# A different order for the LayerNorm stage and the last gates in a fused RG-LRU and convolution layer

## The chip, the cores and the metric

The kernel runs on one core of a Trainium2 chip. The metric is the time of one execution on the device, in microseconds, as the median of several runs. All matrix work is fp32 built from pairs of reduced-precision parts, so TensorE (PE in the profile) is the busiest engine.

## The reference

One layer over 1024 prompt tokens with 16 learned tokens ahead of them, and over 32 tokens of a second stream that has its own state:

```
xn = rms_norm(x, pre_g);  u = xn @ w_in                       # 1024 -> 5 sections of 1024
xr, gr, v, g, gc = split(u)
xr = causal_dwconv(xr, width 4)
r, i = sigmoid(block_diag(xr, w_a)), sigmoid(block_diag(xr, w_x))
a = exp(-8 r softplus(-lam));  b = sqrt(1 - a^2) * (i * xr)
h_t = a_t h_(t-1) + b_t;       y_r = h * silu(gr)
v = causal_dwconv(v * sigmoid(g), width 31)
v = silu(layer_norm(v, lg, lb))                                 # mean and variance over channels
y_c = (v @ w_pw2 + b2) * silu(gc)
y = concat(y_r, y_c) @ w_out;  out = x + rms_norm(y, post_g)
```

The states of both convolutions and of the recurrence are outputs too.

## The kernel before, in words

Channels lie on the 128 partitions, tokens along the free dimension. A section of 1024 columns is eight tiles of 128 channels; one tile of one section is three *chunks* of 352 to 358 tokens. A product is three matmuls, high times high, high times low and low times high (`product`, L702 to L704), and a chunk is eight of them, so 24 matmuls. ScalarE (ACT) makes the high part of each weight tile (`w_hi_part`, L1030). GpSimd (POOL, L583) or, late in the program, VectorE (DVE, L1477) makes the low part. The weights come by DMAs of the SP queue, which wait for the low part of the tile that held the buffer before.

Each engine has one program whose order is written out by hand; an instruction waits for semaphores, and what stands behind it on its engine waits with it. The program has these stages.

*Start.* SP loads tiles of x. ACT takes the sum of squares (L1041) and the root, DVE the reciprocal and then the normalised tile (L1488), which also multiplies by `pre_norm_g`; that vector is spread over all partitions by two matmuls of ones against `g_row` (L809). PE transposes each tile, ACT and DVE split it in two parts.

*Loop over channel tiles 0 to 6.* PE does the five sections and the gates of the recurrence, DVE the 31 taps of the long convolution.

*Last tile (c = 7) and LayerNorm.* PE does section gr of tile 6, then x, gc and gr of tile 7. Between the chunks of x stands the mean over channels, a matmul of the summed channels against a matrix of 1/1024 (L854). DVE subtracts it from the eight tiles of `conv_out` (L1684, `centred`). ACT squares the eight (L1294, `squared`), into five buffers; so the squares of k = 4, 6 and 7 wait for sums made by POOL (L685, `sq_paired`). DVE adds what is left (L1690, `sq_added`). PE multiplies that sum by the matrix of 1/1024 (L873, the variance matmuls, into banks 2 to 4). ACT takes Ln and then Exp (L1315, L1318) to get the reciprocal root. Then for each k DVE multiplies (`normed`, L1699), ACT applies Silu (`normed_silu`, L1335) and takes the high part (`normed_high`, L1344), DVE the low part (`normed_low`, L1704). The high and low parts of k >= 1 lie where `act_hi` and `act_lo` were, so they wait for the last chunk of gr. `last_silu(j)` (L1329) reads the three chunks of gr out of PSUM; one of them lies in a bank that the second pointwise tile uses. Tile 6's part of the recurrence (`root`, `b_part`, `scan`) and tile 7's input copy (`rg_input`) are also on ACT and DVE in this stage.

*Pointwise projection.* Tiles e = 0 and 1 are done together, k by k as `v_lo` allows. Then come e = 2 to 7, each 72 matmuls. The three chunks of the last gates (`last_gates(j)`) stand after e = 1, in e = 3 and in e = 4; chunk j needs ACT to have read chunk j - 1 out of the same two banks (`gates_read`). ACT reads them in `gates_chunk` (L1170), then `decay` and `root`; DVE does `ix_part`, `q_part`, `b_part`, `scan`. `pw_out(k)` (L1731) on DVE takes the result of tile k out of one of two sets of banks, so tile e waits for `pw_out(e - 2)`.

*Output projection*, eight tiles with the norm and the residual.

Of the kernel before, what the change touches and what calls it, by code (L numbers as in the profile page):

```python
# [27 lines left out]
ACT = mybir.ActivationFunctionType  # L28
# [3 lines left out]
KT = D // P  # L32
# [88 lines left out]
N_PW = N_IN  # L121
# [21 lines left out]
def build(nc, x_prompt, x_sample, state_rg_h, state_rg_conv, state_cv_conv, meta_tokens, pre_norm_g,  # L143
# [128 lines left out]
    with ctx:  # L272
# [143 lines left out]
        def _(sp):  # L416
            def load_x(t):
                for row, src, r0, n in x_tiles[t]:
                    if t >= 4:
                        sp.wait_ge(x_normed, t - 3)  # L420
                    sp.dma_start(x_in[row:row + n, t % 4, :], src[r0:r0 + n, :]).then_inc(x_loaded[t % 4], 16)
# [10 lines left out]
                sp.sem_inc(sp_steps, 1)  # L432

            load_x(0)
            for t in range(1, 3):
                load_x(t)
            load_w(0, w_in_cols("g", 0))
# [261 lines left out]
        def _(pe):  # L699
# [6 lines left out]
            def chunk(s, j, bank=None, between={}):  # L706

                bank = BANK[s][j] if bank is None else bank
                c0, n = (META + j * OCH, OCH) if s in ("gr", "gc") else XCH[j]
                w = WSLOT[s]  # L710
                for k in range(KT):
                    mm = product(ps[:, bank, 0:n], WHI[w][:, k], WLO[w][:, k],
                                 act_hi[:, k, c0:c0 + n], act_lo[:, k, c0:c0 + n], k == 0, k == KT - 1)
                    if k in between:
                        turn_x(between[k])
                mm.then_inc(proj, 1)
# [147 lines left out]
            pe.wait_ge(centred, KT)  # L864
            chunk("gc", 2, LAST_BANK["gc"][2])

            pe.wait_ge(w_los, N_IN)
            pe.wait_ge(gc_read, 2 * KT - 1)
            chunk("gr", 0, LAST_BANK["gr"][0])
            pe.wait_ge(x_read, 3 * KT)  # L870
            pe.wait_ge(sq_added, len(SQ_DVE))
            for j in range(3):
                pe.matmul(ps[:, VAR_BANK + j, 0:C_CH], mean_w[:, :], sqs[:, 0, j * C_CH:(j + 1) * C_CH],  # L873
                          start=True, stop=True).then_inc(sq_used, 1)
            for j in range(1, 3):
                chunk("gr", j, LAST_BANK["gr"][j])


# [27 lines left out]
            for e in range(2, KT):  # L906
                if e == KT - 1:
                    pe.wait_ge(gates_read, 6 * KT)
                    pe.wait_ge(cv_saved, 2 * KT)
                    pe.wait_ge(rg_saved, 2 * KT)  # L910
                    pe.wait_ge(h_saved, 2 * KT)
                    for k in range(KT):
                        mm = pe.transpose(ps[0:NOUT, k // 4, k % 4 * P:(k % 4 + 1) * P],
                                          states[:, k, :], ident[:, :])
                    mm.then_inc(st_turned, 1)
                pe.wait_ge(late_los, LATE_PW + e + 1)
                pe.wait_ge(yc, e - 1)
                for k in range(KT):
                    for j in range(3):
                        mm = pw_product(e, k, j)  # L920
                    if e in (3, 4) and k == 2:
                        last_gates(e - 2)
                mm.then_inc(pw, 1)


# [95 lines left out]
        def _(act):  # L1021
# [7 lines left out]
            def w_hi_part(slot, stage):  # L1029
                A(WHI[slot], wstage[:, stage], ACT.Copy).then_inc(w_his, 1)  # L1030

            act.dma_start(g_row[0:1, :], pre_norm_g).then_inc(g_loaded, 16)
            act.preload_act_table(ACT.Sqrt)
            act.wait_ge(consts, 6)

# [98 lines left out]
                act.wait_ge(q_done, c + 1)  # L1134
                A(rc[:, :], rc[:, :], ACT.Sqrt, scale=0.25).then_inc(root_done, 1)

            def rg_input_pair(c, n, banks):

                act.wait_ge(proj, n + 2)
                A(rg_in[:, RPAD:RPAD + 716].rearrange("p (j n) -> p j n", j=2),  # L1140
                  ps[:, banks[0]:banks[0] + 2, 0:358], ACT.Copy).then_inc(x_read, 1)

            def rg_input_end(c, b, n, fst, banks):

                act.wait_ge(proj, n + 3)
                A(rg_in[:, RPAD + 716:RPAD + META + SEQ], ps[:, banks[2], 0:324], ACT.Copy).then_inc(x_read, 1)
                A(rg_in[:, R_SAMPLE_IN:R_SAMPLE_IN + DEC], ps[:, banks[2], 324:356], ACT.Copy).then_inc(x_read, 1)
                act.wait_ge(st_read, c + 1)
                act.wait_ge(x_read, 3 * c + 3)
                if not fst:  # L1150
                    act.wait_ge(ix_done, c)
                A(rg_x[:, :], rg_in[:, 0:R_LEN], ACT.Identity, scale=par_rg[:, b, P_RW:P_RW + 1],
                  bias=par_rg[:, b, P_RB:P_RB + 1]).then_inc(rtap0, 1)
# [52 lines left out]
            def tile(i, c0, fst=False, last=False):  # L1206
# [27 lines left out]
                if not fst:  # L1234
# [1 line left out]
                    act.preload_act_table(ACT.Silu)  # L1236
                    silu_gr(n + 6, BANK["gr"], c - 1)
                    silu_gr_end(n + 6, BANK["gr"][2])
                rg_input_pair(c, n + 9, BANK["x"])
                rg_input_end(c, b, n + 9, fst, BANK["x"])  # L1240
                hi_of(i, c0, W_NEXT_G, WSLOT["gr" if last else "g"], n + 12)
                act.wait_ge(proj, n + 13)
                if not fst:
# [39 lines left out]
            act.wait_ge(proj, n + 3)  # L1283
            w_hi_part(WSLOT["gr"], 1)
            rg_setup(c, 1, False, True)
            rg_input_pair(c, n + 3, LAST_BANK["x"])
            root(c - 1)

            def centred_square(k):

                act.wait_ge(centred, k + 1)
                if k in (4, 6, 7):
                    act.wait_ge(sq_paired, {4: 1, 6: 2, 7: 3}[k])
                A(sqs[:, SQ_SLOT[k], :], conv_out[:, k, :], ACT.Square).then_inc(squared, 1)  # L1294

            for k in range(3):
                centred_square(k)
            rg_input_end(c, 1, n + 3, False, LAST_BANK["x"])
            for k in range(3, KT):
                centred_square(k)  # L1300
            act.preload_act_table(ACT.Silu)
            act.wait_ge(proj, n + 8)
            act.wait_ge(sgc_out, 16 * c)
            silu_pair(silu_gc[:, 0:2 * OCH], LAST_BANK["gc"][0], gc_read)
            act.wait_ge(w_loaded[0], 16 * 21)
            w_hi_part(0, 0)
            act.wait_ge(proj, n + 9)
            silu_chunk(silu_gc[:, 2 * OCH:TO], LAST_BANK["gc"][2], gc_read)
            act.wait_ge(w_loaded[1], 16 * 21)
            w_hi_part(1, 1)  # L1310
            act.preload_act_table_set("natural_log_exp_and_others")

            for j in range(3):
# [3 lines left out]
            act.wait_ge(ln_rstd, 3)  # L1317
            A(rstd_b[:, :], rstd_b[:, :], ACT.Exp, scale=-0.5).then_inc(ln_rstd, 1)  # L1318
            act.preload_act_table(ACT.Silu)

            def pw_weight(e):
                act.wait_ge(w_loaded[e % 2], 16 * (21 + e // 2))
# [23 lines left out]

            normed_silu(0)
            normed_high(0)
            last_silu(0)
            normed_silu(1)  # L1350
            last_silu(1)
            last_silu(2)
            normed_high(1)
            for k in range(2, KT):
                normed_silu(k)
                normed_high(k)
            pw_weight(2)
            act.wait_ge(pw, 1)
            pw_weight(3)
# [1 line left out]
            pw_weight(4)  # L1361
            act.wait_ge(h_done, 2 * c)
            act.wait_ge(b_done, c)
            gates_chunk(c, 1, 0, TAIL_GATE_BANK)
            for j in (1, 2):
                act.wait_ge(pw, j + 2)
                pw_weight(j + 4)
                gates_chunk(c, 1, j, TAIL_GATE_BANK)
            decay(c, 1, False)
            root(c)  # L1370
            act.wait_ge(pw, KT - 3)
            pw_weight(KT - 1)


            act.wait_ge(st_turned, 1)
# [95 lines left out]
        def _(dve):  # L1471
# [210 lines left out]
            for k in range(KT):  # L1682
                t = conv_out[:, k, :].rearrange("p (j n) -> p j n", j=3)
                TT(t, t, ps[:, MEAN_BANK:MEAN_BANK + 3, 0:C_CH], ALU.subtract).then_inc(centred, 1)  # L1684
            for n, (p, q, squares) in enumerate(SQ_DVE):
                dve.wait_ge(squared, squares)
                dve.wait_ge(sq_added, n)
                if n == 1:
                    dve.wait_ge(sq_paired, len(SQ_POOL))
                TT(sqs[:, p, :], sqs[:, p, :], sqs[:, q, :], ALU.add).then_inc(sq_added, 1)  # L1690
            b_part(c - 1)
            scan(c - 1, 0)
            save_h(c - 1)
            w_lo_part(0, 0, N_PW + 1)
            w_lo_part(1, 1, N_PW + 2)
            dve.wait_ge(ln_rstd, 4)

            def normed(k):
# [5 lines left out]
                TT(lo[:, 0:SEQ], conv_out[:, k, 0:SEQ], hi[:, 0:SEQ], ALU.subtract).then_inc(v_lo, 1)  # L1704
                TT(lo[:, SEQ:TO], conv_out[:, k, C_SAMPLE:C_LEN], hi[:, SEQ:TO], ALU.subtract).then_inc(v_lo, 1)  # L1705

            for k in range(2):
                normed(k)
            normed_low(0)
            for k in range(2, 4):  # L1710
                normed(k)
            for k in range(1, KT):
                normed_low(k)
                if k + 3 < KT:
                    normed(k + 3)
                if 2 <= k <= 4:
                    rtap(c, 1, k - 1)
                elif k == 5:
                    dve.wait_ge(rtaps, 3 * c + 3)
                    dve.tensor_copy(rg_xh[:, :], rg_x[:, :]).then_inc(rgxh, 1)  # L1720
                elif k == 6:
                    gate_low(c)
# [19 lines left out]
            w_lo_part(0, 1, N_PW + 4)  # L1742
            pw_out(1)
            w_lo_part(1, 0, N_PW + 5)
            for k in range(2, KT - 1):
                pw_out(k)
                if k < KT - 3:
                    w_lo_part((k + 3) % 3, (k + 1) % 2, N_PW + k + 4)
                if k == 3:
                    ix_part(c)  # L1750
                    q_part(c)
                    b_part(c)
                    scan(c, 1)
                    save_h(c)
            w_lo_part(0, 0, N_OUT + 1)
            yc_low(0)
            pw_out(KT - 1)
# [101 lines left out]
```

## Time and profile before

| | |
|---|---|
| runs | 838.72, 838.86, 840.0 us; median 838.86 |
| profiled execution | 840.0 us, of which the span of the trace is 837.9 |
| PE busy | 812.0 us, 97% of the span |
| DVE, ACT, POOL busy | 602.7, 330.4, 219.5 us |
| granted TensorE clock, mean | 0.991 of full |

A busy share says how long an engine worked, not whether its work was in the way. Here PE is busy nearly all the time. What matters is the list of stretches in which it is not, and the ones in which its clock was lower.

### The profile page before, as it was taken

What the parts mean: (1) busy time and instruction counts of PE and PEld (TensorE: products, weight loads), DVE (VectorE), ACT (ScalarE), POOL (GpSimd) and SP (SyncE); (2) the same over time, 40 slices, a digit from 0 to 9 for tenths busy, and PEclk for the clock granted to TensorE, in tenths of its full rate; (3) what the DMA queues carried; (4) which work ended last, traced back from release to release, by engine and by line L of the source; (5) the groups of instructions that cost most, each with busy time, mean ns of one, the idle gap of its engine ahead of it and who ended that gap; (6) DMA issues with size and microseconds to landing.
All of it is one profiled execution on the core that took longest, in us unless ns stands there. A gap on an engine that the chain in (4) does not pass through costs nothing. (4 is left out here: it accounts for less than half of the span.)

```text
span 837.9 us, 12146 instructions
## 1 busy us (share of the span) xinstructions
PE 812.0 (97%) x4964; PEld 800.2 (96%) x4964; DVE 602.7 (72%) x580; ACT 330.4 (39%) x478; POOL 219.5 (26%) x135
## 2 busy tenths in 40 slices
PE   6999999999999999999999998999999999999996
PEld 4999999999999899999999997889999999999996
DVE  5579999999999999979979998962428322212225
ACT  7522362362362352362362477921417212211221
POOL 4244432433433424433443514010110000000000
PEclk8999999999999999999999999999999999999999
DMA  8411211211211121211211300432191111011047
GB/s 263 88 52 51 76 52 52 83 44 51 76 50 51 65 61 51 79 47 51 72 54 51 102 25 1 154 98 68 66 335 38 51 52 51 25 50 50 25 136 278
DMA packets 78706, 65.44 MB, mean 78 GB/s; under 512 B 2556, under 2 KB 71804, under 8 KB 78675
## 3 DMA queue, kind: packets, MB, share of 16 engines
q1 hardware_dynamic: 77776, 63.91, 23.7%
q0 software_dynamic: 896, 1.12, 0.6%
q8 instruction: 19, 0.31, 0.2%
q14 instruction: 13, 0.10, 0.0%
q10 hardware_dynamic: 2, 0.00, 0.0%
HBM read 51.77 MB, written 13.25 MB: 78 GB/s over the span
## 5 line engine op out<-in xcount | busy, mean ns | idle before, releaser
L702 PE MATMUL ps<-act_hi,w_hi 128*128 128x352 f32 (+5 forms) x1320 | 433.2, 328 | 10.5 <-ACT silu_gc L1163 3.2
L704 PE MATMUL ps<-act_hi,w_lo 128*128 128x352 f32 (+5 forms) x1320 | 429.0, 325 | 0.0
L703 PE MATMUL ps<-act_lo,w_hi 128*128 128x352 f32 (+2 forms) x1128 | 367.2, 326 | 0.0
L1556 DVE SCALAR_TENSOR_TENSOR ps<-cv_in,par_cv,ps 128x1086 f32<-128x1086 f32 x232 | 313.7, 1352 | 7.2
L702 PEld LDWEIGHTS ps<-act_hi,w_hi 128*128 128x128 f32 x1320 | 249.4, 189 | 13.7 <-issue 6.2
L704 PEld LDWEIGHTS ps<-act_hi,w_lo 128*128 128x128 f32 x1320 | 249.6, 189 | 0.1
L703 PEld LDWEIGHTS ps<-act_lo,w_hi 128*128 128x128 f32 x1128 | 213.6, 189 | 0.2
L583 POOL TENSOR_TENSOR w_lo<-wstage,w_hi 128x1024 fp32r<-128x1024 f32 x40 | 96.5, 2421 | 115.1 <-ACT w_hi L1030 115.0
L1030 ACT ACTIVATE w_hi<-wstage 128x1024 fp32r<-128x1024 f32 x64 | 66.7, 1053 | 102.2 <-PE ps L704 91.9
L1477 DVE TENSOR_TENSOR w_lo<-wstage,w_hi 128x1024 fp32r<-128x1024 f32 x24 | 32.4, 1353 | 65.7 <-ACT w_hi L1030 65.7
L702 PE MATMUL ps<-act_lo,w_hi 128*128 128x416 f32 (+2 forms) x192 | 63.4, 330 | 0.0
L703 PE MATMUL ps<-yc_lo,w_hi 128*128 128x416 f32 (+2 forms) x192 | 62.2, 324 | 0.0
L703 PE MATMUL ps<-yr_lo,w_hi 128*128 128x416 f32 (+2 forms) x192 | 62.0, 323 | 0.0
L704 PE MATMUL ps<-act_lo,w_lo 128*128 128x416 f32 (+2 forms) x192 | 61.9, 323 | 0.0
L610 POOL TENSOR_TENSOR y_rg<-rb,y_rg 128x1024 f32<-128x1024 f32 x8 | 19.2, 2400 | 105.7 <-DVE rb L1608 78.6
L1785 DVE TENSOR_TENSOR ssq<-ssq,ps 128x416 f32<-128x416 f32 (+2 forms) x18 | 9.3, 519 | 45.4 <-ACT ps L1412 45.4
L604 POOL TENSOR_TENSOR rg_xl<-rg_x,rg_xh 128x1080 fp32r<-128x1080 f32 x8 | 21.1, 2635 | 70.1 <-ACT rg_xh L1157 46.1
L589 POOL TENSOR_SCALAR tanh_g<-tanh_g 128x1072 f32<-128x1072 f32 x8 | 23.4, 2930 | 54.6 <-ACT tanh_g L1226 44.1
L702 PEld LDWEIGHTS ps<-act_lo,w_hi 128*128 128x128 f32 x192 | 36.2, 188 | 0.2
L703 PEld LDWEIGHTS ps<-yr_lo,w_hi 128*128 128x128 f32 x192 | 36.2, 188 | 0.1
L703 PEld LDWEIGHTS ps<-yc_lo,w_hi 128*128 128x128 f32 x192 | 36.1, 188 | 0.1
L704 PEld LDWEIGHTS ps<-act_lo,w_lo 128*128 128x128 f32 x192 | 36.1, 188 | 0.1
(181 smaller groups left out, 785.2 us busy)
## 6 DMA issues: line engine op xcount, KB each, us to landing
wstage<-in_w_in SPq DMA_DIRECT2D x40, 512.0 KB, 3.8
wstage<-in_w_out SPq DMA_DIRECT2D x16, 512.0 KB, 3.6
silu_spill<-silu_gc SPq DMA_DIRECT2D x8, 528.0 KB, 2.7
yr_spill<-y_rg SPq DMA_DIRECT2D x8, 528.0 KB, 2.7
silu_l<-silu_spill SPq DMA_DIRECT2D x8, 528.0 KB, 4.5
yr<-yr_spill SPq DMA_DIRECT2D x1, 4224.0 KB, 12.7
wstage<-in_cv_w_pw SPq DMA_DIRECT2D x8, 512.0 KB, 5.1
x_in<-in_x_prompt SPq DMA_DIRECT2D x7, 512.0 KB, 6.5
```

What stands on the lines that cost most here:

```text
L583: TT(WLO[slot], wstage[:, stage], WHI[slot], ALU.subtract).then_inc(w_los, 1)
L589: pool.tensor_scalar(tanh_g[:, :], tanh_g[:, :], 1.0, None, ALU.add).then_inc(one_added, 1)
L604: TT(rg_xl[:, :], rg_x[:, :], rg_xh[:, :], ALU.subtract).then_inc(rgxl, 1)
L610: TT(y_rg[:, 0:SEQ], rb[:, META:META + SEQ], y_rg[:, 0:SEQ], ALU.mult).then_inc(y_done, 1)
L702: pe.matmul(out, wh, xh, start=start, stop=False)
L703: pe.matmul(out, wh, xl, start=False, stop=False)
L704: return pe.matmul(out, wl, xh, start=False, stop=stop)
L1030: A(WHI[slot], wstage[:, stage], ACT.Copy).then_inc(w_his, 1)
L1477: TT(WLO[slot], wstage[:, stage], WHI[slot], ALU.subtract).then_inc(late_los, 1)
L1556: STT(out=acc, in0=src, scalar=w, in1=acc, op0=ALU.mult, op1=ALU.add).then_inc(taps, 1)
L1785: TT(ssq[:, c0:c0 + n], ssq[:, c0:c0 + n], ps[:, 3, 0:n], ALU.add).then_inc(o_ssq, 1)
```

## The change

It moves work and adds or removes none. The load of `g_row` goes from ACT's queue to SP's, behind the two loads of x tile 0. On PE the variance matmuls go ahead of chunk 0 of the last gr, and `last_gates(1)` and `last_gates(2)` both go into e = 2. On ACT the whole of `rg_input`, and a weight split, go ahead of `root(c-1)` and the squares; the Silu table is loaded ahead of the squares; the split of weight tile 1 goes behind Exp; the Silus of k = 1 to 5 go between the three `last_silu`, ahead of the high parts; `gates_chunk` 1 and 2, `decay` and `root` go ahead of the weight splits of e = 5 to 7. On DVE `b_part` goes ahead of the sums of squares, the low part of weight tile 1 behind `normed_low(0)`, all `normed` ahead of `normed_low(1)`, and tile 7's recurrence ahead of `pw_out(2)`.

```diff
@@ sync
             load_x(0)
+            sp.dma_start(g_row[0:1, :], pre_norm_g).then_inc(g_loaded, 16)
             for t in range(1, 3):
                 load_x(t)
@@ tensor
             chunk("gc", 2, LAST_BANK["gc"][2])
-            pe.wait_ge(w_los, N_IN)
-            pe.wait_ge(gc_read, 2 * KT - 1)
-            chunk("gr", 0, LAST_BANK["gr"][0])
             pe.wait_ge(x_read, 3 * KT)
             pe.wait_ge(sq_added, len(SQ_DVE))
             for j in range(3):
                 pe.matmul(ps[:, VAR_BANK + j, 0:C_CH], mean_w[:, :], sqs[:, 0, j * C_CH:(j + 1) * C_CH],
                           start=True, stop=True).then_inc(sq_used, 1)
-            for j in range(1, 3):
+            pe.wait_ge(w_los, N_IN)
+            pe.wait_ge(gc_read, 2 * KT - 1)
+            for j in range(3):
                 chunk("gr", j, LAST_BANK["gr"][j])
...
-                    if e in (3, 4) and k == 2:
-                        last_gates(e - 2)
+                    if e == 2 and k in (2, 5):
+                        last_gates(1 if k == 2 else 2)
@@ scalar
-            act.dma_start(g_row[0:1, :], pre_norm_g).then_inc(g_loaded, 16)
...
-            rg_input_pair(c, n + 3, LAST_BANK["x"])
+            rg_input(c, 1, n + 3, False, LAST_BANK["x"])
+            act.wait_ge(w_loaded[0], 16 * 21)
+            w_hi_part(0, 0)
             root(c - 1)
-            for k in range(3):
-                centred_square(k)
-            rg_input_end(c, 1, n + 3, False, LAST_BANK["x"])
-            for k in range(3, KT):
-                centred_square(k)
             act.preload_act_table(ACT.Silu)
+            for k in range(KT):
+                act.wait_ge(centred, k + 1)
+                if k in (4, 6, 7):
+                    act.wait_ge(sq_paired, {4: 1, 6: 2, 7: 3}[k])
+                A(sqs[:, SQ_SLOT[k], :], conv_out[:, k, :], ACT.Square).then_inc(squared, 1)
             act.wait_ge(proj, n + 8)
             act.wait_ge(sgc_out, 16 * c)
             silu_pair(silu_gc[:, 0:2 * OCH], LAST_BANK["gc"][0], gc_read)
-            act.wait_ge(w_loaded[0], 16 * 21)
-            w_hi_part(0, 0)
             act.wait_ge(proj, n + 9)
             silu_chunk(silu_gc[:, 2 * OCH:TO], LAST_BANK["gc"][2], gc_read)
-            act.wait_ge(w_loaded[1], 16 * 21)
-            w_hi_part(1, 1)
...
             act.preload_act_table(ACT.Silu)
+            act.wait_ge(w_loaded[1], 16 * 21)
+            w_hi_part(1, 1)
...
             normed_high(0)
+            for k in range(1, 4):
+                normed_silu(k)
             last_silu(0)
-            normed_silu(1)
+            normed_silu(4)
             last_silu(1)
+            normed_silu(5)
             last_silu(2)
-            normed_high(1)
-            for k in range(2, KT):
-                normed_silu(k)
+            for k in range(1, KT - 1):
                 normed_high(k)
+                if k < 3:
+                    normed_silu(k + 5)
+            normed_high(KT - 1)
...
-            gates_chunk(c, 1, 0, TAIL_GATE_BANK)
-            for j in (1, 2):
-                act.wait_ge(pw, j + 2)
-                pw_weight(j + 4)
+            for j in range(3):
                 gates_chunk(c, 1, j, TAIL_GATE_BANK)
             decay(c, 1, False)
             root(c)
-            act.wait_ge(pw, KT - 3)
-            pw_weight(KT - 1)
+            for e in range(5, KT):
+                act.wait_ge(pw, e - 2)
+                pw_weight(e)
@@ vector
+            b_part(c - 1)
             for n, (p, q, squares) in enumerate(SQ_DVE):
...
-            b_part(c - 1)
             scan(c - 1, 0)
             save_h(c - 1)
             w_lo_part(0, 0, N_PW + 1)
-            w_lo_part(1, 1, N_PW + 2)
             dve.wait_ge(ln_rstd, 4)
...
-            for k in range(2):
+            for k in range(3):
                 normed(k)
             normed_low(0)
-            for k in range(2, 4):
+            w_lo_part(1, 1, N_PW + 2)
+            for k in range(3, KT):
                 normed(k)
             for k in range(1, KT):
                 normed_low(k)
-                if k + 3 < KT:
-                    normed(k + 3)
...
             w_lo_part(1, 0, N_PW + 5)
+            ix_part(c)
+            q_part(c)
+            b_part(c)
+            scan(c, 1)
+            save_h(c)
             for k in range(2, KT - 1):
                 pw_out(k)
                 if k < KT - 3:
                     w_lo_part((k + 3) % 3, (k + 1) % 2, N_PW + k + 4)
-                if k == 3:
-                    ix_part(c)
-                    q_part(c)
-                    b_part(c)
-                    scan(c, 1)
-                    save_h(c)
```

## Rows read from the trace of the kernel before

**Rows 1.** Waits of PE: who waited for whom, us in total, times, longest
```profile
PE ps L702 <- ACT silu_gc L1163: 3.2, 1, 3.2
...
PE ps L702 <- DVE act_lo L1705: 2.5, 4, 1.1
```

**Rows 2.** Timeline of PE, 499 to 559: start, us, what, idle before
```profile
499.60 0.32 PE L704 MATMUL ps<-act_hi,w_lo 128*128 128x356 f32 x1
...
511.33 0.32 PE L704 MATMUL ps<-act_hi,w_lo 128*128 128x352 f32 x1
514.88 0.63 PE L702 MATMUL ps<-act_hi,w_hi 128*128 128x352 f32 x1 [3.23 <-ACT silu_gc L1163]
...
520.33 1.99 PE L873 MATMUL ps<-sqs,mean_w 128*128 128x362 f32 x6
...
530.47 0.40 PE L702 MATMUL ps<-v_hi,w_hi 128*128 128x352 f32 x1 [0.45 <-DVE v_lo L1705]
...
557.59 0.33 PE L702 MATMUL ps<-rg_xh,gate_h 128*128 128x360 f32 x1
```

**Rows 3.** Stretch: length, busy PE, PEld, DVE, ACT, POOL, granted clock, DMA share, GB/s
```profile
515.00:516.00 1.00, 1.00 (x4) 1.00 (x5) 0.90 (x2) 1.00 (x3) 0.00 (x0) 0.50 0.00 0
```

**Rows 4.** Timeline of ACT, 497 to 529
```profile
497.96 1.11 ACT L1135 ACTIVATE rc<-rc 128x1080 f32<-128x1080 f32 x1 [1.66 <-DVE rc L1635]
...
503.44 1.29 ACT L1152 ACTIVATE rg_x<-rg_in,par_rg 128x1080 f32<-128x1080 f32 x1 [0.37 <-issue]
...
512.69 1.28 ACT L1301 ACT_TABLE_LOAD   x1
...
521.13 1.78 ACT L1315 ACTIVATE sqs<-ps,eps_col 128x362 f32<-128x362 f32 x3 [2.85 <-PE ps L873]
...
526.46 1.30 ACT L1335 ACTIVATE conv_out<-conv_out,par 128x1086 f32<-128x1086 f32 x1 [1.09 <-DVE conv_out L1699]
527.79 1.06 ACT L1344 ACTIVATE v_hi<-conv_out 128x1024 fp32r<-128x1024 f32 x1
...
528.87 0.45 ACT L1329 ACTIVATE y_rg<-ps 128x352 f32<-128x352 f32 x1
```

**Rows 5.** Squares, POOL's sums (ns min/median/max), and DVE's last three sums
```profile
L1294 ACT ACTIVATE sqs<-conv_out x8: 1093/1110/1115, 499.2 to 511.6; 128x1086 f32<-128x1086 f32 x8
...
L685 POOL TENSOR_TENSOR sqs<-sqs x3: 2115/2124/3394, 501.5 to 508.1; 128x1086 f32<-128x1086 f32 x3
...
512.70 4.08 DVE L1690 TENSOR_TENSOR sqs<-sqs 128x1086 f32<-128x1086 f32 x3 [3.62 <-ACT sqs L1294]
```

**Rows 6.** ACT after the pointwise pass: weight of e = 4, first gates
```profile
564.19 1.06 ACT L1030 ACTIVATE w_hi<-wstage 128x1024 fp32r<-128x1024 f32 x1 [6.78 <-DMA wstage<-in_cv_w_pw]
...
565.60 0.55 ACT L1170 ACTIVATE rd<-ps,par_rg 128x360 f32<-128x360 f32 x1
```

**Rows 7.** Tile 7's recurrence: last gate read on ACT, last scan on DVE
```profile
588.20 0.56 ACT L1170 ACTIVATE rd<-ps,par_rg 128x360 f32<-128x360 f32 x1
...
597.64 2.32 DVE L1606 TENSOR_TENSOR_SCAN rb<-ra,rc 128x1040 f32<-128x1040 f32 x1
```

**Rows 8.** Timeline of the start, 0 to 16, all engines
```profile
0.73 0.52 ACTq L1032 DMA_DIRECT2D g_row<-in_pre_norm_g  x1
...
1.21 1.37 SPq L421 DMA_DIRECT2D x_in<-in_x_prompt  x3
...
2.49 3.75 PE L809 MATMUL ps<-g_row,ones 1*128 1x512 f32 x4 [2.49 <-DMA g_row<-in_pre_norm_g]
...
4.96 1.06 ACT L1041 ACTIVATE sq_junk<-x_in 128x1024 f32<-128x1024 f32 x1 [2.39 <-DMA x_in<-in_x_prompt]
...
6.67 1.28 DVE L1488 SCALAR_TENSOR_TENSOR x_norm<-x_in,sums,ps 128x1024 f32<-128x1024 f32 x1
...
8.10 5.36 PE L726 MATMUL ps<-ident,x_norm 128*128 128x128 f32 x24 [1.87 <-DVE x_norm L1488]
...
15.92 0.40 PE L702 MATMUL ps<-act_hi,w_hi 128*128 128x358 f32 x1 [2.46 <-DVE act_lo L1497]
```

More of the change, by code:

```diff
@@ L1135, in root, with rg_input @@
                 A(rc[:, :], rc[:, :], ACT.Sqrt, scale=0.25).then_inc(root_done, 1)
-            def rg_input_pair(c, n, banks):
+            def rg_input(c, b, n, fst, banks=BANK["x"]):
                 act.wait_ge(proj, n + 2)
@@ L1141, in rg_input_pair @@
                   ps[:, banks[0]:banks[0] + 2, 0:358], ACT.Copy).then_inc(x_read, 1)
-            def rg_input_end(c, b, n, fst, banks):
                 act.wait_ge(proj, n + 3)
@@ L1238, in tile @@
                     silu_gr_end(n + 6, BANK["gr"][2])
-                rg_input_pair(c, n + 9, BANK["x"])
-                rg_input_end(c, b, n + 9, fst, BANK["x"])
+                rg_input(c, b, n + 9, fst)
                 hi_of(i, c0, W_NEXT_G, WSLOT["gr" if last else "g"], n + 12)
@@ L1285, in _ @@
             rg_setup(c, 1, False, True)
-            rg_input_pair(c, n + 3, LAST_BANK["x"])
+            rg_input(c, 1, n + 3, False, LAST_BANK["x"])
+            act.wait_ge(w_loaded[0], 16 * 21)
+            w_hi_part(0, 0)
             root(c - 1)
-            def centred_square(k):
+            act.preload_act_table(ACT.Silu)
+            for k in range(KT):
                 act.wait_ge(centred, k + 1)
@@ L1294, in centred_square @@
                 A(sqs[:, SQ_SLOT[k], :], conv_out[:, k, :], ACT.Square).then_inc(squared, 1)
-            for k in range(3):
-                centred_square(k)
-            rg_input_end(c, 1, n + 3, False, LAST_BANK["x"])
-            for k in range(3, KT):
-                centred_square(k)
-            act.preload_act_table(ACT.Silu)
             act.wait_ge(proj, n + 8)
```

## The prediction, made before the changed kernel was run

> **What bounds the kernel now.** I read the busy times first: PE works 812.0 of 837.9 us. So only what stops PE, or slows its clock, makes time. The waits of PE come second. Two of them lie where the change works: 3.2 us for `silu_gc`, and 2.5 us in four waits for `act_lo` [rows 1]. A third of 0.45 us stands at the first pointwise matmul [rows 2]. That is 6.2 us, all that could be won in this stage. The timeline of PE shows the order: chunk gc 2 starts its last matmul at 511.33, gr 0 can't start before 514.88, the variance matmuls come at 520.33, the pointwise pass begins at 530.47 and ends at 557.59 [rows 2]. From gr 0 on the clock was at its lower level for a while (0.50 of full, so 1.2 GHz, between 515 and 516) [rows 3]. Gr 0's 24 matmuls took 520.33 - 514.88 = 5.45 us. The 72 between 499.60 and 511.33 took 11.73, 3.91 a chunk, so the idle time cost another 1.54 us.
>
> **Part A: squares, variance and what follows them.** ACT works in order, so I lay out its new order with old durations. The last chunk of x ends at 499.92 [rows 2]. The two copies of `rg_input` and their hand-over take about 0.9 (estimated from the gap ahead of L1152, whose idle is 0.37, and copies below 0.45), then `rg_x` 1.3 [rows 4]: 502.0. The weight split is a 1024-wide copy of 1.06 [rows 4, 6]: 503.1. Then `root`, which now ran at 497.96 with its table already in place, needs a table load, 1.28, and itself 1.11 [rows 4]: 505.5. Then the Silu table, 1.28: 506.8. Only now does the first square start; before it started at 499.2 [rows 5]. That is the step that decides: three things have gone ahead of the squares on the one engine that makes them, and the start is 7.6 us late.
>
> Part of this comes back, since the squares now find all centred tiles ready. They follow each other at 1.0 (1.11 with overlap) until they wait for POOL's sums. Squares 0 and 1 end at 508.9; POOL's first sum, 2.12 [rows 5], at 511.1; its second at 513.2; square 6 follows the second and square 7 the third. The third took 3.39 before, when a DVE sum of two SBUF operands ran beside it, and the other two 2.12 [rows 5]. The same pair meets again at 513.3, since square 5 ends there and frees DVE's first sum. If DVE starts first, POOL ends at 516.7, square 7 at 517.9 and DVE's three sums, 4.08 [rows 5], at 522.0. If POOL starts first, all is 1.3 earlier: 520.8. I take 522.1, as the same meeting went before, and keep 520.8 for the low end.
>
> The Trainium skill has a rule for this meeting (SBUF — State Buffer, "SBUF: two separate sides"): DVE and GpSimd share a port pair as an exclusive lock, and whichever starts first makes the other wait for the whole instruction. The trace agrees, with 3.39 against 2.12 us. By that rule the sum is 1.3 us lower if POOL starts first.
>
> The variance matmuls used to hide behind gr 0. Now nothing on PE stands between gc 2 and them: PE is idle from 511.65 to 522.1, 10.4 us where it was 3.2. `silu_gc` is no longer waited for, as its table is there and the squares are done by 518. The clock was low after 3.2 us of idle [rows 2, 3] and I take it as low here too, at the same 1.54. Variance and three chunks of gr then end at 522.1 + 1.55 + 1.54 + 11.73 = 536.9. Before, gr ended at 530.0.
>
> Behind it ACT decides again. At the low clock the three variance results come at half pace, so Ln, which ended 2.6 after the first variance matmul (521.13 + 1.78 - 520.33) [rows 2, 4], ends some 4.1 after it, 526.2. Exp (1.1), Silu table (1.28) and the weight split (1.0) bring ACT to 529.6; Silu and high part of k = 0, 2.41 together (526.46 to 528.87) [rows 4], to 532.0. DVE's low part of k = 0 is there at 533.4, so PE has no wait at 536.9; the first 0.45 goes. But then come Silu 1, 2, 3, `last_silu(0)`, Silu 4, `last_silu(1)`, Silu 5, `last_silu(2)`: at 1.2 a Silu and 0.4 a `last_silu`, with Silu 3 held to 535.7 by DVE, which splits weight tile 1 ahead of `normed(3)`. They end at 540.5. Pointwise tile e = 1 writes the bank that `last_silu(2)` reads. PE reaches it at 536.9 + 1.47 = 538.4 and waits 2.1. High part and low part of k = 1 follow, 1.1 + 1.25: 542.8, and PE wants them at 540.5 + 1.47 = 542.0: another 0.8. From k = 2 on ACT needs 2.4 and later 1.2 us for each k, DVE up to 2.5 with a tap, PE 2.93 (18 matmuls): no more waits, so the four for `act_lo` go. The pass ends at 542.8 + 7 x 2.93 = 563.4 against 557.59: **+5.8**. With POOL first it is +4.5. If the clock were not low in the variance matmuls, 1.5 less again.
>
> **Part B: the gates in e = 2.** The first gates start at 557.59 and take about 1.0; three k's of one tile are 27 matmuls, 4.4. PE reaches `last_gates(1)` at 563.0 by the old clock. It needs ACT to have read gates 0. ACT does that behind the weight split of e = 4, which waits for its DMA until 564.19; the second read starts at 565.60 and takes 0.55 [rows 6]: 566.15. In e = 3 that read was long done; now PE waits 566.2 - 563.0 = **3.2**. The idle gap is as long as the one in rows 2 after which the clock fell. If it falls it costs up to 1.5 more, if not 0; I take **0.8**. `last_gates(2)` is 4.4 later and needs a read of 1.1: no wait. From the last gate read to the end of tile 7's scan were 588.20 to 600.2, 12.0 [rows 7]. Now the read is at about 572.6, the scan ends at 584.6 and `pw_out(2)` at 586.1. Tile e = 4 wants it at 558.6 + 3.2 + 2.0 + 2 x 11.7 = 587.2. So DVE's detour is covered with 1.1 to spare; without that cover each us of it is PE's. The weight splits of e = 5 to 7 wait behind it on ACT, with a whole tile of PE, 11.7, to hide them. SP's loads of weights 6 and 7 and the 4 MB load of `yr` move with `pw_out` and the scan, beside busy PE both before and after: 0.
>
> **Part C: `g_row`.** It is issued third on SP, at about 1.67 (between the first and second of the x loads) [rows 8], instead of 0.73. On an empty queue it took 2.49 - 0.73 = 1.76, which would give 3.4. But x tile 0 is in front of it, and that is waited for until 4.96 [rows 8]. If it lands with that tile, about 5.0, the L809 matmuls, 3.75, end at 8.75 instead of 6.24. The first normalised tile, which starts at 6.67, goes to about 8.8, 2.1 later; 0.2 of it I give back at the third tile, whose x lands late. The transposes at 8.10 and the first projection at 15.92 are that chain's next links [rows 8], and PE is never again idle enough to make up for it: **+1.9**. Low end: landed at 3.4, matmuls done at 7.2, +0.5. High end: it shares the engines with x tile 1 and lands a us later, +2.9. The g_row issue takes nothing off ACT's path, as ACT is idle until 4.96.
>
> The Trainium skill (DMA: Bandwidth & Descriptors, "Queues, rings and completion order") says that completion is not first-in, first-out per issuing engine. A small transfer on few rings may thus report ahead of a large one. By that rule the landing could be nearer 3.4 and the term nearer +0.5; no row shows `g_row` on this queue.
>
> **The sum.** 5.8 + 3.2 + 0.8 + 1.9 = 11.7. Against the profiled execution, 840.0 (span 837.9 and 2.1 around it), that is 851.7. The median of the runs is 838.86, 1.1 below that execution, so I forecast 838.9 + 11.7 = **850.6**.
>
> **Rivals.**
> *The small ends.* POOL goes first (4.5), the clock holds after the gates (0), `g_row` lands early (0.5): 4.5 + 3.2 + 0.5 = 8.2, so 847.1; with a clock that holds in the variance matmuls too, 845.6. For it: each is a matter of a fraction of a us. Against: they are three separate things.
> *The large ends.* `g_row` at +2.9, the clock falls at the gates (1.5), and DVE's detour misses e = 4 by 1 us: 5.8 + 3.2 + 1.5 + 2.9 + 1 = 14.4, so 853.3.
> *The cover holds.* The squares end no later than now, since POOL's sums bound them and not their start, and the other two steps hide. Then the variance is ready at 516.8, PE idles 1.9 more, and of the 3.0 of later waits nearly all goes: 838 to 840, no change. Against: the squares are 8 x 1.0 us of work and took 13.5, from 499.2 to 512.7 [rows 4, 5]; so at most 5.5 us of lateness could hide in them, and the start is 7.6 late.
> *The other side: the pointwise feed.* The Silus done ahead keep PE fed through the whole pass, 6.2 is won and the squares are soon enough. It decides at the time of the variance matmuls: the pass ends 41.3 after them, so it is a gain only if they start before 557.6 - 41.3 = 516.3, and pays the 5.1 of B and C only from 511.2 on. Best case 838.9 - 6.2 + 3.2 = 835.9. Against: gc 2 itself ends at 511.65.
>
> **How the numbers follow.** The forecast has 0.72 and its own range is 848.5 to 852.8. The small ends have 0.13, the large ends 0.09, no change 0.03, the gain 0.03. A range of 845.8 to 853.8 leaves out the last two and half of the large ends. This measurement can tell about 0.2%, 1.7 us, from nothing: faster 0.03, same 0.03, slower 0.94.
>
> **What would show it.** PE idle once for 9 to 10.5 us ahead of L873, with the releaser L1690, and no wait for `silu_gc`; the first square near 506.8 plus the shift of the start; half clock right after; a wait of about 2 us at the pointwise pass for `y_rg` L1329; a wait of about 3.2 in e = 2 for `rd` L1170; L809 starting near 5.0. The prediction is wrong if the squares start before 503, if the gates are read before the DMA of e = 4 lands, or if L809 starts before 4.

## The result

The changed kernel takes 852.3 us (median of 4 runs, 850.8 to 855.9) against 839.35 for the kernel before. The ratio is 1.0161, with a 95% interval of 1.0125 to 1.0197. Run again beside the kernel before on one chip it took 852.4 against 838.6, a ratio of 1.0157 (1.0143 to 1.0171). The forecast was 850.6, with a range of 845.8 to 853.8.

| | before | after |
|---|---|---|
| profiled execution, span, us | 840.0, 837.9 | 852.15, 850.0 |
| PE busy, us | 812.0 | 813.0 |
| granted TensorE clock, mean | 0.991 | 0.982 |

PE does the same work. What has grown is the time in which it waits or runs slowly. The waits of PE in the changed kernel (waiter, releaser, us in total, times, longest) answer to [rows 1]:

```profile
PE ps L871 <- DVE sqs L1683: 10.5, 1, 10.5
PE ps L810 <- DMA g_row<-in_pre_norm_g: 4.9, 1, 4.9
PE ps L703 <- DVE act_lo L1489: 3.8, 2, 2.9
PE ps L703 <- POOL rg_xl L605: 3.2, 3, 2.1
PE ps L703 <- ACT rd L1167: 3.1, 1, 3.1
...
PE ps L703 <- ACT y_rg L1319: 1.1, 1, 1.1
PE ps L703 <- DVE act_lo L1696: 0.7, 1, 0.7
```

The 3.2 us for `silu_gc` is gone, and a wait of 10.5 for the sums of squares stands in its place. The pointwise pass waits once for `last_silu` (1.1) and once for a low part (0.7), instead of four times for 2.5 and once for 0.45. There is a new wait of 3.1 for the read of gates 0. At the start PE waits for `g_row` until 4.9 us.

ACT in the changed kernel shows why the sums are late. These are its timeline rows from the last chunk of x to the last square (start, us, what, idle before), which answer to [rows 4, 5]:

```profile
501.29 0.44 ACT L1143 ACTIVATE rg_in<-ps 128x324 f32<-128x324 f32 x1 [4.95 <-PE ps L705]
...
501.90 1.29 ACT L1149 ACTIVATE rg_x<-rg_in,par_rg 128x1080 f32<-128x1080 f32 x1
503.10 1.04 ACT L1031 ACTIVATE w_hi<-wstage 128x1024 fp32r<-128x1024 f32 x1
504.16 1.28 ACT L1135 ACT_TABLE_LOAD   x1
505.45 1.11 ACT L1135 ACTIVATE rc<-rc 128x1080 f32<-128x1080 f32 x1
506.57 1.28 ACT L1286 ACT_TABLE_LOAD   x1
507.87 4.11 ACT L1293 ACTIVATE sqs<-conv_out 128x1086 f32<-128x1086 f32 x4
512.26 3.36 ACT L1293 ACTIVATE sqs<-conv_out 128x1086 f32<-128x1086 f32 x3 [0.28 <-POOL sqs L686]
518.11 1.11 ACT L1293 ACTIVATE sqs<-conv_out 128x1086 f32<-128x1086 f32 x1 [2.49 <-POOL sqs L686]
```

`rg_x`, a weight split, `root` with its table load and the Silu table fill 501.9 to 507.85 with no gap. Only then does the first square start. Before, it started at 499.2 [rows 5]. Of the difference 1.3 us come from what ran earlier: the copy at 501.29 waits for the chunk of x that ended at 499.92 before [rows 2]. The last square waits 2.49 us for POOL's third sum.

On PE the matmuls that answer to [rows 2] are these, at the variance, the first gates and the second gates:

```profile
523.48 1.54 PE L871 MATMUL ps<-sqs,mean_w 128*128 128x362 f32 x2 [10.49 <-DVE sqs L1683]
...
565.11 0.33 PE L703 MATMUL ps<-rg_xh,gate_h 128*128 128x360 f32 x1
...
573.73 0.64 PE L703 MATMUL ps<-rg_xh,gate_h 128*128 128x360 f32 x1 [3.12 <-ACT rd L1167]
```

And the clock, as in [rows 3] (stretch, length, busy time of PE, PEld, DVE, ACT and POOL, granted clock, DMA share, GB/s):

```profile
523.48:529.10 5.62, 5.62 (x13) 4.03 (x14) 5.59 (x5) 2.72 (x4) 3.28 (x2) 0.50 0.00 0
573.70:577.00 3.30, 3.27 (x11) 3.30 (x12) 0.24 (x1) 1.12 (x2) 0.00 (x0) 0.51 0.01 3
```

PE ran at 1.2 GHz for 5.6 us behind the long wait and for 3.3 us behind the wait for the gates. Each costs half its length against 2.4 GHz.

The first gates came at 557.59 before and come at 565.11 now, 7.5 us later: 1.3 from what ran before it (how much of that is `g_row` is taken up below) and 6.2 from the LayerNorm stage. The gates stage then adds 3.1 of waiting and about 1.6 of slow clock. That makes the 12.1 by which the span grew, within 0.2.

### The profile page after: what moved, and what is told of

The parts are those of the page before. It is cut to its first block and busy times, and to the rows that moved or that the text cites. A ratio compares the mean times of both kernels' runs of the same rounds, so it can differ in the third digit from the quotient of the medians.

```text
span 850.0 us, 12146 instructions
## 1 busy us (share of the span) xinstructions
PE 813.0 (96%) x4964; PEld 801.4 (94%) x4964; DVE 602.6 (71%) x580; ACT 329.5 (39%) x478; POOL 219.5 (26%) x135
## 3 DMA queue, kind: packets, MB, share of 16 engines
q0 software_dynamic: 896, 1.12, 0.6%
```

## The experiments

First four parts of the change were put alone into the kernel before (e1 to e4); the order of the Silus and DVE's order in the LayerNorm stage were not run there by themselves. Then parts were taken back out of the changed kernel (e5 to e7). The rest looks for a better version (e8 to e10) and settles two open points (e11, e12). All were timed in five rounds beside the kernel before. Its median was 839.4 for e1 to e4, 838.1 for e5 to e8 and 838.6 for e9 to e12. Differences are medians beside the kernel before on the same chip. The changed kernel was not timed on the chip of e5 to e8. There each distance to the kernel before is set against the changed kernel's, which is 13.0 in the first result and 13.8 in e12. Where the interval of the ratio includes 1, the text says so.

**e1: the variance matmuls first, alone.**

```diff
-            pe.wait_ge(w_los, N_IN)
-            pe.wait_ge(gc_read, 2 * KT - 1)
-            chunk("gr", 0, LAST_BANK["gr"][0])
             pe.wait_ge(x_read, 3 * KT)
             pe.wait_ge(sq_added, len(SQ_DVE))
...
+            pe.wait_ge(w_los, N_IN)
+            pe.wait_ge(gc_read, 2 * KT - 1)
+            chunk("gr", 0, LAST_BANK["gr"][0])
```

> The kernel before with one part alone: the variance matmuls ahead of chunk 0 of the last gr on PE. Theory (the late squares are what costs, the order on PE only exposes them): the sums of squares are ready at 516.8 as before, so PE idles about 5.1 us ahead of the variance matmuls instead of 3.2 ahead of gr 0; gr ends some 1.6 us later, but the pointwise pass is fed by DVE in its later part, so the time moves by 0 to +0.8 us, with most of the waits for act_lo gone. Rival (the order on PE is itself the loss, since a stretch of PE work no longer covers the sums): +5 us or more.

Measured 840.8 against 839.4, ratio 1.0019 (1.0010 to 1.0028). The row of the variance matmuls in e1:

```profile
514.98 3.96 PE L870 MATMUL ps<-sqs,mean_w 128*128 128x362 f32 x6 [5.27 <-DVE sqs L1690]
```

The wait is 5.3 us and not 10.5, since the sums are in time. Before, the six records took 1.99 [rows 2]; here they took 3.96, as the clock is low behind the wait, until 521. It moved by 1.4, above the 0 to 0.8 expected and far from the rival's 5. The order on PE is a small loss by itself.

**e2: the late squares alone.**

```diff
             rg_input_pair(c, n + 3, LAST_BANK["x"])
+            rg_input_end(c, 1, n + 3, False, LAST_BANK["x"])
+            act.wait_ge(w_loaded[0], 16 * 21)
+            w_hi_part(0, 0)
             root(c - 1)
+            act.preload_act_table(ACT.Silu)
...
             for k in range(3):
                 centred_square(k)
-            rg_input_end(c, 1, n + 3, False, LAST_BANK["x"])
             for k in range(3, KT):
                 centred_square(k)
-            act.preload_act_table(ACT.Silu)
```

> The kernel before with ACT's part alone: the whole of rg_input, the weight split and root, each ahead of the squares, and the Silu table loaded ahead of them; PE and DVE keep their order. Theory: the first square starts near 506.8, the last ends near 517.9, silu_gc is read at 518.7, so PE idles about 7 us ahead of gr 0, and DVE, which does scan and two weight splits behind its sums, starts the normalisation 5 us later: the time rises by 5 to 6.5 us. Rival (POOL's sums bound the squares, not their start): the last square ends within 1 us of 512.7 and the time stays within 1 us.

Measured 843.8, ratio 1.0059 (1.0045 to 1.0073): +4.4, just under the 5 to 6.5 expected. PE waited 7.0 us for `silu_gc`, as forecast. The squares from the fifth on in e2:

```profile
509.31 2.11 ACT L1298 ACTIVATE sqs<-conv_out 128x1086 f32<-128x1086 f32 x2 [0.28 <-POOL sqs L685]
511.57 1.11 ACT L1298 ACTIVATE sqs<-conv_out 128x1086 f32<-128x1086 f32 x1 [0.15 <-POOL sqs L685]
515.17 1.11 ACT L1298 ACTIVATE sqs<-conv_out 128x1086 f32<-128x1086 f32 x1 [2.48 <-POOL sqs L685]
```

The last square ended at 516.28, for 512.67 in the kernel before, so the rival, that POOL bounds the squares wherever they start, falls. POOL follows the squares. The late squares cost this much while PE keeps its old order, and e1 and e2 together make 5.8. In the changed kernel, which has both, the LayerNorm stage grew by 6.2, so the new order on PE does not make the late squares much dearer.

**e3: `g_row` behind x tile 0, alone.** The one line on SP, and ACT's line gone.

> The kernel before with g_row's load alone moved to the SP queue behind x tile 0. Theory: it lands with x tile 0 at about 4.9, the first normalised tile starts 2.1 us later, and 1.3 to 1.9 us of it reach the end: +1.3 to +1.9 us. Rival (the start has slack, as PE waits for the third x tile anyway): under 0.5 us.

Measured 840.3, ratio 1.0014 (1.0005 to 1.0023): +0.9, between the two expectations. PE waited for `g_row` until 4.8 us. The landing was right. The first normalised tile started at 8.63 for 6.67, 2.0 later. By the interval 0.4 to 1.9 of it reach the end; where the rest goes is not shown.

**e4: the gates in e = 2, alone** (the PE, ACT and DVE parts of it together, since ACT's and DVE's orders depend on each other).

> The kernel before with the last gates alone moved (PE: both in e = 2; ACT: gates, decay and root ahead of the weight splits of e = 5 to 7; DVE: the recurrence ahead of pw_out(2)). Theory: PE waits about 3.2 us in e = 2 for ACT's read of gates 0, which stands behind the weight split of e = 4 and its DMA; with 1.5 us more where the clock falls after it: +3.2 to +4.7 us. Rival (the wait only takes the place of slack that DVE's earlier recurrence gives back later): under 1 us.

Measured 845.05, ratio 1.0066 (1.0053 to 1.0080): +5.65, more than the top of the expectation. The wait was only 2.9 us. The clock made the rest, as the windows of e4 show:

```profile
566.00:568.00 2.00, 2.00 (x8) 2.00 (x8) 0.00 (x0) 1.04 (x2) 0.00 (x0) 0.50 0.00 0
568.00:570.00 2.00, 2.00 (x9) 2.00 (x8) 0.00 (x0) 0.08 (x1) 0.00 (x0) 0.50 0.00 0
570.00:572.00 2.00, 2.00 (x11) 2.00 (x10) 0.00 (x0) 0.00 (x0) 0.00 (x0) 0.69 0.00 0
```

PE was busy all through and still at 1.2 GHz until after 570, some 6 us after its wait ended at 565.3. In the changed kernel the low clock behind the same wait lasted 3.3 us.

The four parts add up: 1.4 + 4.4 + 0.9 + 5.65 is 12.3 us, and by the ratios 1.58% for the 1.57% to 1.61% of the changed kernel. So the parts cost nearly the same alone and together.

**e5: gates 0 read first, in the changed kernel.**

```diff
             act.wait_ge(pw, 2)
-            pw_weight(4)
             act.wait_ge(h_done, 2 * c)
             act.wait_ge(b_done, c)
-            for j in range(3):
+            gates_chunk(c, 1, 0, TAIL_GATE_BANK)
+            pw_weight(4)
+            for j in range(1, 3):
                 gates_chunk(c, 1, j, TAIL_GATE_BANK)
```

> The changed kernel with one thing turned: ACT reads gates 0 before it splits the weight of e = 4, so the read no longer waits for that weight's DMA. Theory: the 3.1 us wait of PE in e = 2 goes and the clock stays at its upper level there; both together are worth 4.5 to 5.5 us against the changed kernel, so about 847 us, or +7.5 us on the kernel before. Rival (the wait is for the gates themselves, or the recurrence on DVE then holds e = 4): the time stays within 1.5 us of the changed kernel's.

Measured 847.2, which is 9.1 above the kernel before and so 3.9 to 4.7 less than the changed kernel, for 4.5 to 5.5 expected. The spans of the two profiles, 845.0 and 850.0, differ by 5.0. The wait for `rd` is no longer in the list, the other waits of the stage are as they were, and the clock stays at 1.00 there. So the gates' loss, 4.8 in the trace of the changed kernel, is within the noise all from one short ACT read that stood behind a DMA for a later tile, and the clock that fell for it.

**e6: the squares early, in the changed kernel.** ACT's old order up to the split of weight 0.

> The changed kernel with ACT's old order up to the squares: root, three squares, the end of rg_input, five squares, Silu table, silu_gc, weight split. All else as changed, so the variance matmuls still stand ahead of gr 0. Theory: the sums are ready 5.3 us earlier, PE idles 5.2 us instead of 10.5 ahead of the variance matmuls, and the time falls by 4.5 to 5.5 us, to about 847 us. Rival (the clock and the later feed of the pointwise pass are what costs, and they stay): it falls by under 2 us.

Measured 846.3, 8.2 above the kernel before and so 4.8 to 5.6 less than the changed kernel, for 4.5 to 5.5 expected. PE waited 5.0 instead of 10.5 for the sums:

```profile
PE ps L871 <- DVE sqs L1698: 5.0, 1, 5.0
```

The rival falls. Taken out, this is the largest part; put in alone, the gates (e4) are larger.

**e7: the old order of the Silus, in the changed kernel.**

```diff
-            for k in range(1, 4):
-                normed_silu(k)
             last_silu(0)
-            normed_silu(4)
+            normed_silu(1)
             last_silu(1)
-            normed_silu(5)
             last_silu(2)
-            for k in range(1, KT - 1):
+            normed_high(1)
+            for k in range(2, KT):
+                normed_silu(k)
                 normed_high(k)
-                if k < 3:
-                    normed_silu(k + 5)
-            normed_high(KT - 1)
```

> The changed kernel with ACT's old order of the Silus: last_silu 0, 1, 2 right behind the first high part, then Silu and high part in turn for each k. Theory: the waits of PE for last_silu (1.1 us) and for the low part of k = 1 (0.7 us) go and nothing takes their place, as gr 2 ends after ACT is there: 1.5 to 1.8 us less than the changed kernel. Rival (last_silu(2) then holds ACT until gr 2 ends, and the later Silus are late for PE): no gain or a loss.

Measured 850.4, 12.3 above the kernel before and so 0.7 to 1.5 less than the changed kernel, for 1.5 to 1.8 expected. The wait for `y_rg` is gone, and 0.9 us for one low part is left where there were 1.1 and 0.7. The intervals of e7 and of the changed kernel overlap (1.0125 to 1.0158 against 1.0143 to 1.0171), so the list of waits supports this more than the time does.

**e8: the Silu table in POOL's shadow.** In the kernel before ACT waits 2.4 us for POOL ahead of square 7, and PE waits for the read of gc that stands behind that square.

```diff
-            for k in range(3, KT):
+            for k in range(3, KT - 1):
                 centred_square(k)
             act.preload_act_table(ACT.Silu)
...
             silu_pair(silu_gc[:, 0:2 * OCH], LAST_BANK["gc"][0], gc_read)
+            centred_square(KT - 1)
```

On DVE, `b_part` goes into the wait for POOL's third sum, and the low part of weight 1 into the wait for the first high part. The three taps, the cast and the gate weights of tile 7 go behind `pw_out(1)`, and gates 0 goes into e = 2 on PE. On ACT the Silu of k = 1 goes ahead of the three `last_silu`.

> A version made to beat both, from the kernel before. ACT loads the Silu table and reads gc chunks 0 and 1 while it would wait for POOL's third sum, ahead of square 7, so gr 0 needs no wait. DVE does b_part after POOL's third sum and before its own second, and the low part of weight 1 in its wait for the first high part; the three taps of tile 7's short convolution, their split and gates 0 go behind pw_out(1) (gates 0 in e = 2). Theory: PE's 3.2 us wait and the slow clock behind it (1.5) go, a wait of 1.2 ahead of the variance matmuls comes, and the waits for act_lo (2.5) nearly go: 6 to 8 us less than the kernel before, about 832. Rival (DVE and ACT bind the pass anyway, so what gr 0 wins is waited for later at act_lo): under 2 us less.

Measured 833.4 against 838.1, ratio 0.9942 (0.9928 to 0.9955): 4.7 less, under the 6 to 8 expected. ACT in e8:

```profile
507.89 1.28 ACT L1302 ACT_TABLE_LOAD   x1
509.19 0.76 ACT L1164 ACTIVATE silu_gc<-ps 128x704 f32<-128x704 f32 x1
510.28 1.12 ACT L1295 ACTIVATE sqs<-conv_out 128x1086 f32<-128x1086 f32 x1 [0.34 <-POOL sqs L685]
```

The table load and the read fit into the wait, of which 0.34 us is left. PE had no wait ahead of gr 0. What kept it from more is on DVE and POOL:

```profile
518.09 3.40 DVE L1479 TENSOR_TENSOR w_lo<-wstage,w_hi 128x1024 fp32r<-128x1024 f32 x1
...
518.00 2.40 POOL L610 TENSOR_TENSOR y_rg<-rb,y_rg 128x1024 f32<-128x1024 f32 x1 [7.81 <-DVE rb L1610]
```

POOL's product began 0.09 us earlier, and DVE's split took 3.40 instead of 1.2. The normalisation started 2.2 us later than with a split of 1.2, and PE waited 1.4 for the first low part. This meeting is not new in e8: in the kernel before the product began at 520.59, the split at 520.68, and it took 3.36.

**e9: the first step of e8 alone.**

> The kernel before with the first step of e8 alone: Silu table and the read of gc chunks 0 and 1 ahead of square 7 on ACT. Theory: PE's 3.2 us wait ahead of gr 0 goes, and the low clock behind it; but the pointwise pass is then fed by DVE at its old times, so what is won is waited for there: the pass ends as before and the time moves by under 1 us. Rival (the wait ahead of gr 0 was all that mattered, and it is the gain of e8): 4 to 5 us less.

Measured 838.6 against 838.6; the interval (0.9996 to 1.0014) includes 1. The first pointwise matmul in e9:

```profile
529.75 0.40 PE L702 MATMUL ps<-v_hi,w_hi 128*128 128x352 f32 x1 [3.81 <-DVE v_lo L1706]
```

The 3.2 us did not disappear. A wait of 1.4 came ahead of the variance matmuls, and the wait for the first low part, which was 0.45 before [rows 2], is 3.81 here. The low clock moved too, to 530 to 534, behind that wait. Only with DVE's part is the wait of the kernel before worth anything.

**e10: e8 with POOL's product on DVE.**

```diff
+            dve.wait_ge(h_done, 2 * c)
+            dve.wait_ge(gr_read, 2 * c)
+            TT(y_rg[:, 0:SEQ], rb[:, META:META + SEQ], y_rg[:, 0:SEQ], ALU.mult).then_inc(y_done, 1)
+            TT(y_rg[:, SEQ:TO], rb[:, R_SAMPLE:R_SAMPLE + DEC], y_rg[:, SEQ:TO], ALU.mult).then_inc(y_done, 1)
             save_h(c - 1)
```

> e8 with the product of tile 6's recurrence and its gate on DVE instead of POOL. Theory: in e8 DVE's split of weight 0 took 3.4 us instead of 1.2, as POOL's product ran beside it; DVE's own product costs 1.4, so DVE reaches the normalisation about 0.8 us sooner and PE's 1.4 us wait for the first low part shrinks by as much: 0.5 to 1 us less than e8. Rival (no conflict, DVE waits for ACT's Exp anyway): same or 1 us more.

Measured 831.6, ratio 0.9919 (0.9905 to 0.9932) to the kernel before, 7.0 us under it and 20.8 under the changed one. The rows that answer to those of e8:

```profile
517.75 1.23 DVE L1696 TENSOR_TENSOR y_rg<-rb,y_rg 128x1024 f32<-128x1024 f32 x1
...
519.12 1.21 DVE L1478 TENSOR_TENSOR w_lo<-wstage,w_hi 128x1024 fp32r<-128x1024 f32 x1
```

The product takes 1.2 on DVE where it took 2.4 on POOL, and the split is back at 1.2. PE's wait for the first low part is 0.4. The gain over e8, 1.8 by the medians or 2.3 by the distances to the kernel before, is more than the 0.5 to 1 expected. 1.0 of it is that wait; where the rest comes from stays open.

**e11: `g_row` on SP, but ahead of x tile 0.**

> The kernel before with g_row's load on the SP queue, but ahead of x tile 0. Theory (what costs is the place behind x tile 0, not the queue): it lands near 2.5 us as from ACT's queue, the L809 matmuls start there, x tile 0 lands up to 0.4 us later: within 0.5 us of the kernel before. Rival (a small load on the queue that carries x is late wherever it stands): L809 starts after 4 us and the time rises by about 1 us.

Measured 838.6 against 838.6; the interval (0.9993 to 1.0011) includes 1. PE waited for `g_row` until 2.5 us, as from ACT's queue. So the cost in e3 is the place behind the 512 KB of x tile 0, and not the queue.

**e12: the changed kernel again.**

> The changed kernel itself once more, for a closer figure beside the kernel before on one chip. Theory: 12 to 14 us above it, with a spread of several us between executions, as the clock behind PE's two long waits stays low for 3 us in some and 6 in others. Rival (the first result's spread came from the chip): all within 1.5 us of each other.

Measured 852.4, from 850.7 to 853.0. That is 13.8 above the kernel before. The spread is 2.3 us here and was 5 in the first result, where one execution took 855.9. In this profile the low clock behind the variance wait, which ended at 522.70, lasted 5.2 us, for 5.6 in the first. Behind the gates, where the wait ended at 573.45, it lasted 5.6, for 3.3:

```profile
577.00:578.00 1.00, 1.00 (x5) 1.00 (x4) 0.00 (x0) 0.00 (x0) 0.00 (x0) 0.50 0.00 0
578.00:580.00 2.00, 2.00 (x11) 2.00 (x11) 0.00 (x0) 0.00 (x0) 0.00 (x0) 0.73 0.00 0
```

So the length of the slow stretch does change from one execution to the next. The waits are more alike: 10.5 both times, and 3.1 and 3.6.

## Why the prediction was right, and where it was not

The measured 852.3 lies in the range, 1.7 above the forecast. By the steps of the prediction:

- *The squares start 7.6 us late.* Right. The first started at 507.87, which is 506.6 without the shift of 1.3, for 506.8 forecast. e2 and e6 show the same from both sides: +4.4 when it is put in, 4.8 to 5.6 less when it is taken out.
- *POOL's third sum meets DVE's first.* It went as in the kernel before: DVE began first, and POOL's sum took 3.46 us for its usual 2.11, as it took 3.39 for 2.12 [rows 5]. The variance matmuls started at 523.48, or 522.15 without the shift, for 522.1.
- *The clock behind this wait.* Low, as taken, but the term was mis-sized: 5.6 us at 0.50 cost 2.8, for 1.54. In the second profile (e12) it was 5.2 us, so 2.6.
- *The pointwise pass waits for `last_silu(2)` and for k = 1.* Right in kind, at 1.12 and 0.70 for 2.1 and 0.8. The slow clock made PE later than I had it, and a late PE waits less. The two errors nearly cancel: the pass ended 6.2 later for 5.8.
- *The gates.* The wait was 3.12 for 3.2. The clock term was too small: I took half of a fall, 0.8. It fell in all the profiles that have this wait, for 3.3 us in one and some 6 in another. This part cost 4.8 in the first profile and 5.65 alone (e4), and undone it gave 3.9 to 4.7 (e5), for 4.0. So the clock terms missed by 1.3 at the variance and by 0.8 here in the first profile; the part as a whole missed by 1.7 in e4.
- *DVE's detour is covered.* Right. `pw_out(2)` ran from 593.89 to 595.20, and PE started e = 4 at 596.0, 0.8 later, for 1.1 forecast. e5, which removes the wait for the gates, shows no new wait of PE there.
- *`g_row`.* The landing was right: PE started on it at 4.90, and ACT on x tile 0 at 5.03, so the small load landed about with the tile, as forecast. The term was probably too large: 1.3 in the pair of traces and 0.9 in e3 (0.4 to 1.9), for 1.9. The delay of the first tile was 2.1 and that of the first projection 1.67 (17.59 for 15.92). But single executions differ by as much as this term. The last wait of PE for a split of the start ended between 26.67 and 28.05 in the seven profiles with `g_row` on ACT's queue, the kernel before being the latest of them, and between 28.95 and 29.99 in the six that have it behind x tile 0. What the move costs in the end rests on e3's median, not on the 1.3.

The two clock terms were too small, and the waits of the pointwise pass and probably `g_row` too large. That the sum came within 1.7 us is in part luck: these errors have opposite signs. Of the rivals, the small ends would have needed an upper clock behind the gates, which did not happen in any profile with that wait. Of the large ends only the low clock at the gates came, 1.6 for 1.5. "The cover holds" falls by e2, and "the pointwise feed" falls as PE waited 10.5 us before the pass.

## What to carry to other kernels

An instruction on an in-order engine is costed by what stands behind it: here what was put ahead of the squares (4.4 alone), and one weight split and its DMA ahead of a 0.55 us read (5.65 alone), made most of the loss. Work put ahead of a long wait of PE is cover; moving it behind the wait cost 1.4 here (e1). A wait that is taken away moves to the next late thing (e9), so look for the second one first; and an idle engine in front of another engine's result (ACT for POOL) is the place where a table load costs nothing.

## What the runs showed of the hardware that I had not expected

*The price of a gap on PE is not its length.* After waits of 2.8 to 10.5 us in the LayerNorm stage, in the pointwise pass and at the gates the granted clock was 0.50, and stayed there with PE busy, for some 3.3 us in some stretches and for 5.2 to 6 in others. At the gates the same program gave both (the changed kernel and e12). A shorter wait can do it too, and need not: behind the 2.0 us wait for `rg_xl` that ended at 288.59 in the kernel before the clock was low from 289 to 293, and behind the same wait in e1 it stayed at 1.00. The 3 us wait for the gates thus cost 4.8 us in the first profile and 5.65 alone (e4). The Trainium skill (TensorE: Matmul & The Clock Gate, "What's actually happening") describes this gate as a throttle that activity releases; the rows agree on its two levels.

*A port shared by DVE and POOL stretches either one.* DVE's 1.2 us split took 3.40 when POOL's product had begun 0.09 us before it, and POOL's 2.1 us sum took 3.46 beside a DVE sum that began first:

```profile
514.40 1.29 DVE L1683 TENSOR_TENSOR sqs<-sqs 128x1086 f32<-128x1086 f32 x1 [4.38 <-ACT sqs L1293]
...
L686 POOL TENSOR_TENSOR sqs<-sqs x3: 2110/2110/3457, 510.1 to 514.6; 128x1086 f32<-128x1086 f32 x3
```

The rule of the Trainium skill that the prediction quotes (SBUF — State Buffer, "SBUF: two separate sides"), that whichever starts first holds the other up, fits both, and e10 shows that it can pay to give POOL's work to DVE.

*A 4 KB load behind 512 KB.* It was issued at 1.66 and used at 4.90, 3.2 us later. From ACT's queue it took 1.76 [rows 8], and at the head of SP's (e11) the same.
